# A two-block transformer kernel: norms between stages taken tile by tile, their scale moved into the transposing matrix or onto the logits, meta rows in column groups

## The chip, the cores and the metric

The kernel runs on one core of a Trainium2 chip. The metric is device time in microseconds, the median of several executions. Nothing but this one program runs on the core; there is no communication.

## The reference, cut to what matters

All tensors are fp32. A sequence of 256 rows of 1024 numbers goes through two blocks. The first has 16 learned meta rows ahead of the sequence.

```python
def first_block(x, meta_tokens, ...):
    h = _layer_norm(jnp.concatenate([meta, x], axis=1), ln0_g, ln0_b)
    p = h @ w_in + b_in
    u_s5, q, k, v, o_pre, i_pre, f_pre, g_s5, g_m = _split_columns(p)
    y_s5 = _s5_mixer(u_s5, ...)                      # linear recurrence over the rows
    z = jax.nn.gelu(y_s5) @ s5_w_glu
    y_s5 = z[..., :D_MODEL] * jax.nn.sigmoid(z[..., D_MODEL:])
    qk = jax.nn.silu(_causal_depthwise_conv(jnp.concatenate([q, k], axis=-1), ...))
    hm = _mlstm_mixer(q_h, k_h, v_h, i_pre, f_pre)   # four heads, gated linear attention
    hm = _head_norm(hm, m_norm_g)
    y_m = (jax.nn.sigmoid(o_pre) * hm) @ m_w_out
    mix = jax.nn.sigmoid(g_s5) * y_s5 + jax.nn.sigmoid(g_m) * y_m
    h = _layer_norm(ALPHA * h + mix @ w_o, ln1_g, ln1_b)
    ff = jnp.square(jax.nn.relu(h @ w_up + b_up)) @ w_down
    h = _layer_norm(ALPHA * h + ff, ln2_g, ln2_b)
    return h[:, N_META:]

def second_block(x, ...):
    h = rmsnorm(x, attn_norm)
    proj = h @ w_in
    # block attention and a gated delta rule, each 512 columns wide
    x = x + jnp.einsum('bse,ed->bsd', mix, w_out)
    h = rmsnorm(x, ffn_norm)
    y = hierarchical_moe(h, ...)   # top group of 4, two of its 8 experts, 32 experts in all
    return rmsnorm(x + y, final_norm)
```

`rmsnorm(x, gain)` is x / sqrt(mean(x * x) + eps) * gain, row by row; `_layer_norm` subtracts the row's mean first and has a gain and a bias.

## The kernel before, in words

The five engines' programs are written out by hand in `build`: one function each for SyncE (`sp`), TensorE (`pe`), ScalarE (`act`), VectorE (`dve`) and GpSimd (`pool`). An engine runs its list in order and waits on semaphores; no scheduler moves anything. `full(name)` and `filled(name)` are the signal that a product stands in its PSUM bank and the wait for it, `read(name)` and `drained(name)` the same for the bank's emptying. `bank_plan` deals the eight banks round robin in the order in which TensorE's products are listed; a product waits in `free` until its bank's last user has been read. Weights come through a ring of four slots of 2 MB (`stream_plan`) on SyncE's queue, each slot loaded again when the products that read it are through.

Rows are kept in two forms: `tokA` and `tokB` with 128 tokens on the partitions (two tiles, m = 0, 1, of 1024 columns), and `hT`, transposed, eight tiles t of 128 channels by 256 tokens (272 with the meta rows). Each norm is made on the token form, and TensorE transposes the result by a product with the identity.

The order of the work around the change is:

- **Start.** VectorE takes the layer norm's statistics of both tiles and of the meta rows (`layer_stats`, L1372 to L1387), one root on ScalarE for all three, then scales (L1396, L1399); TensorE transposes per t the meta rows and both tiles (L436, L438).
- **First block.** Products u, the state-space input, q and k, the gates' columns `if`, then v and o in token form. v has six products (L471 to L476): for each half of its 1024 columns the 16 meta rows, tile 0 and tile 1, each with 8 slices of the contraction and 512 output columns. ScalarE copies them into `vaug`, GpSimd adds the bias. Then gates g (`gates(0, 8)`), y (L500, four groups of 32 output rows), g again, z (GELU of y in, L517), the four heads, `oT`, `ym`, and the four products of w_o (L565), k = 2n + m for tile m and half n of the columns, in the order 0, 1, 2, 3. VectorE adds them to `tokA`.
- **Into the FFN.** `normalised` (L1617): four statistics, one root for both tiles, two scalings into `tokB`. `transposed("h1T", 2)` (L574 to L583) waits for both tiles. ScalarE drains each t into `hT` and copies it again into `xs` as its high part (fp32r); VectorE subtracts to get the low part (`lo`, L1631). Each FFN product is made of three with high and low parts (`three`, L590 to L594). Four products of a zero tile (L588) open banks 4 to 7, in which all the down products are summed over 16 chunks of the hidden width; the chunks run in a loop of four per turn. GpSimd meanwhile applies the layer norm's gain and bias to `tokA` (L2088 to L2090).
- **Out of the FFN.** The sums are added to `tokA` (L1674), layer norm with gain and bias on VectorE (L1679, L1680), squares on ScalarE (L1173), and `rms` (L1685) scales both tiles into `tokB` before `transposed("x2T", 3)`.
- **Second block.** Products `gab`, `gqkv` and so on, attention, delta rule, four products of w_out (L810 to L833), then the same `mean_square`, `rms` and `transposed("x3T", 4)`, the router's logits (L835 to L838), the choice of experts on VectorE, sums of counts (L842 to L846), the gathering of rows (L854), and the experts in pairs.

## Time and profile before

| | us |
|---|---|
| median of 3 runs | 1061.64 |
| lowest, highest | 1061.44, 1064.36 |
| the profiled execution | 1061.8 |
| its span on the core | 1060.2 |
| TensorE busy in the span | 971.4 |
| VectorE busy | 541.0 |
| ScalarE busy | 315.0 |
| GpSimd busy | 92.3 |
| TensorE's granted clock, mean over the span | 0.964 |

The span runs from the first to the last instruction; the 1.6 us between it and the execution's own time lie around it. Busy shares say which engine has the most work, not which one the end waits for; for that one reads the waits and the chain. A product in fp32 leaves two matmul records, a transpose and an fp32r product one, and the length of a record is a latency: records overlap, so what one costs in a row of its like is the distance between starts. The granted clock is 1.00 for 2.4 GHz and 0.50 for 1.2 GHz.

### The profile page before, as it was taken

How to read it: one execution, taken by the hardware profiler on the slowest of the kernel's cores; microseconds unless marked ns; L12 is line 12 of the kernel's file. 1: busy time of each engine (PE TensorE's matmuls, PEld its weight loads, DVE VectorE, ACT ScalarE, POOL GpSimd, SP SyncE). 2: the span in 40 equal slices, each digit the busy share in tenths (PEclk: the TensorE clock that was granted, in tenths of full speed). 3: DMA queues.
4: the chain of work that ended last, by engine and by line, in shares of the span. 5: the costliest groups of instructions: out<-in, count | busy, mean ns of one | idle time of the engine just before them, and what ended most of it. 6: DMA issues, size and time to landing. Idle time of an engine off the chain costs nothing.

```text
span 1060.2 us, 12426 instructions
## 1 busy us (share of the span) xinstructions
PE 971.4 (92%) x4731; PEld 672.4 (63%) x4731; DVE 541.0 (51%) x1088; ACT 315.0 (30%) x590; POOL 92.3 (9%) x135
## 2 busy tenths in 40 slices
PE   4999999999996999999669999977968999999996
PEld 3773468867834999999558876865455444444442
DVE  6599998146216555555434486673331233323334
ACT  4412013222004444444241413532033222222212
POOL 5801110000006000000000000000000000000000
PEclk9999999999997999999979999997968999999998
DMA  9532244332342455455404424020054999999972
GB/s 364 217 104 108 105 159 159 100 139 108 115 147 107 159 181 215 158 198 199 159 1 159 158 81 198 1 80 1 3 215 160 396 406 397 411 406 408 403 296 86
DMA packets 22495, 197.92 MB, mean 187 GB/s; under 512 B 2752, under 2 KB 2880, under 8 KB 4656
## 3 DMA queue, kind: packets, MB, share of 16 engines
q1 hardware_dynamic: 16128, 157.45, 38.7%
q0 software_dynamic: 6000, 38.72, 9.3%
q10 hardware_dynamic: 320, 1.11, 0.3%
q8 instruction: 31, 0.51, 0.2%
q14 instruction: 16, 0.13, 0.0%
HBM read 196.22 MB, written 1.05 MB: 186 GB/s over the span
## 4 chain that ended last, share of the span: by engine, by line
PE 84%; DVE 11%; ACT 3%; issue 1%; DMA 0%; ACTq 0%; DVEq 0%
PE bank L420 20%; PE bank L890 11%; PE bank L428 10%; PE bank L592 6%; PE bank L593 6%; PE bank L594 6%; PE bank L914 5%; PE bank L854 3%; PE bank L928 3%; PE bank L814 3%; DVE scan_region L1797 1%; DVE conv_region L1802 1%; DVE conv_region L1805 1%; PE bank L754 1%; DVE small L1376 1%
## 5 line engine op out<-in xcount | busy, mean ns | idle before, releaser
L420 PE MATMUL bank<-hT,weight_ring 128*128 128x256 f32 (+1 forms) x768 | 171.6, 385 | 0.0
L420 PEld LDWEIGHTS bank<-hT,weight_ring 128*128 128x128 f32 x768 | 146.6, 192 | 24.7 <-issue 2.1
L592 PE MATMUL bank<-split 128*128 128x256 f32 (+1 forms) x384 | 124.3, 324 | 6.5 <-DVE split L1631 6.5
L593 PE MATMUL bank<-split 128*128 128x256 f32 (+1 forms) x384 | 123.8, 323 | 0.0
L594 PE MATMUL bank<-split 128*128 128x256 f32 (+1 forms) x384 | 123.5, 322 | 0.0
L890 PE MATMUL bank<-weight_ring,gate_region 128*64 128x512 f32 x512 | 113.4, 595 | 0.0
L1631 DVE TENSOR_TENSOR split<-weight_ring,split 128x1024 fp32r<-128x1024 f32 x64 | 77.7, 1256 | 40.9 <-ACT split L1152 33.0
L428 PE MATMUL bank<-weight_ring,hT 128*128 128x512 f32 (+1 forms) x192 | 83.4, 593 | 0.0
L592 PEld LDWEIGHTS bank<-split 128*128 128x128 f32 x384 | 74.2, 193 | 12.7 <-issue 4.3
L593 PEld LDWEIGHTS bank<-split 128*128 128x128 f32 x384 | 74.3, 193 | 5.4 <-issue 0.2
L594 PEld LDWEIGHTS bank<-split 128*128 128x128 f32 x384 | 74.2, 193 | 5.2
L890 PEld LDWEIGHTS bank<-weight_ring,gate_region 128*64 128x64 f32 x512 | 35.4, 137 | 66.4 <-issue 64.3
L1949 DVE TENSOR_TENSOR tokA<-tokA,bank 128x512 f32<-128x512 f32 x56 | 36.0, 684 | 66.7 <-PE bank L928 66.7
L428 PEld LDWEIGHTS bank<-weight_ring,hT 128*128 128x128 f32 (+1 forms) x192 | 33.1, 174 | 48.6 <-issue 48.5
L2102 POOL DMA_DIRECT2D state_region<-in_experts_dn x32 | 16.9, 529 | 467.5 <-PE bank L914 235.2
L914 PE MATMUL bank<-state_region,uTp 128*64 128x512 f32 x240 | 54.8, 598 | 0.0
L1936 DVE TENSOR_TENSOR v_region<-v_region,bank 128x256 f32<-128x256 f32 x16 | 6.7, 420 | 91.3 <-ACT v_region L1291 91.3
L854 PEld LDWEIGHTS bank<-split 128*128 128x128 f32 x256 | 34.5, 199 | 16.7 <-issue 11.4
L1152 ACT ACTIVATE split<-weight_ring 128x1024 fp32r<-128x1024 f32 x32 | 32.2, 1052 | 38.8 <-PE bank L594 38.8
L854 PE MATMUL bank<-split 128*128 128x256 f32 x256 | 39.0, 299 | 3.0 <-ACT gate_region L1282 1.9
L1124 ACT ACTIVATE split<-weight_ring 128x1024 fp32r<-128x1024 f32 x32 | 32.0, 1050 | 28.9 <-DVE state_region L1606 28.9
L1652 DVE TENSOR_TENSOR state_region<-state_region 128x256 f32<-128x256 f32 x32 | 13.6, 426 | 45.9 <-ACT state_region L1143 45.6
(440 smaller groups left out, 1396.9 us busy)
## 6 DMA issues: line engine op xcount, KB each, us to landing
weight_ring<-in_stream SPq DMA_DIRECT2D x42, 2048.0 KB, 7.7
weight_ring<-in_experts_gu SPq DMA_DIRECT2D x64, 1024.0 KB, 8.8
state_region<-in_experts_dn POOLq DMA_DIRECT2D x32, 1024.0 KB, 8.2
state_region<-in_ln_g POOLq DMA_DIRECT2D x3, 512.0 KB, 4.9
state_region<-in_ln_b POOLq DMA_DIRECT2D x3, 512.0 KB, 6.0
tokA<-in_x ACTq DMA_DIRECT2D x2, 512.0 KB, 4.4
conv_region<-in_b_in POOLq DMA_DIRECT2D x1, 1024.0 KB, 13.0
out<-tokB SPq DMA_DIRECT2D x2, 512.0 KB, 2.7
```

What stands on the lines that cost most here:

```text
L420: last = nc.tensor.matmul(o, w[:, k, c0:c0 + P], xT[:, k, n0:n1], start=(k == 0), stop=(k == nk - 1))
L428: last = nc.tensor.matmul(o, xT[:, k, n0:n1], w[:, k, :], start=(k == 0), stop=(k == nk - 1))
L592: nc.tensor.matmul(o, l(HI), r(HI), start=start, stop=False)
L593: nc.tensor.matmul(o, l(HI), r(LO), start=False, stop=False)
L594: return nc.tensor.matmul(o, l(LO), r(HI), start=False, stop=stop)
L854: last = nc.tensor.matmul(o[:, QUAD * k:QUAD * (k + 1)], xts[:, h, m, (2 * c + k) * P:(2 * c + k + 1) * P], ptok[:, b, m, :], start=(m == ...
L890: last = nc.tensor.matmul(o[CAP * j:CAP * (j + 1), :], xg[:, i // 2 % 2, k, P * (i % 2) + CAP * j:P * (i % 2) + CAP * (j + 1)], ring[:, (G ...
L914: last = nc.tensor.matmul(ps[2 + half][CAP * j:CAP * (j + 1), :], hidT[:, i % 2, P * k + CAP * j:P * k + CAP * (j + 1)], dnw[(2 * i + j) % ...
L1124: A(ups[:, i, HI, :, :].rearrange("p k n -> p (k n)"), ring[:, s, 1024 * i:1024 * (i + 1)], ACT.Copy)\
L1152: A(dns[:, i, HI, :], ring[:, (base + q) % SLOTS, 2048 + i * D:2048 + (i + 1) * D], ACT.Copy)\
L1631: return V.tensor_tensor(out_, whole, hi.bitcast(FP32), ALU.subtract)
L1949: V.tensor_tensor(part, part, ps[4 + half][:], ALU.add).then_inc(S["added_back"], 1)
```

## The change

It has five parts.

1. **Start.** Statistics, root, scaling and transposes go tile by tile; all of tile 0's eight transposes, then tile 1's, then the meta rows'.
2. **Meta rows of v.** The two products of 16 rows and 512 columns become one product "vm" in one bank: for each of 8 slices, four of 16 rows by 256 columns, one per head, on output partitions 32h to 32h + 15. It stands behind the four other v products, so both v slots of the ring are freed at its end. ScalarE copies it in four pieces, GpSimd adds the bias in four, and the meta rows of the gate columns, weights and products of head h move to the same partitions. On ScalarE the gates 4 to 7 are drained ahead of the wait for the convolution instead of behind it.
3. **Into the FFN.** The w_o products run in the order 0, 2, 1, 3, and each half's statistics are taken as soon as it is added. Root and scaling go per tile, and so do the transposes. The high part of `xs` is copied by VectorE, not ScalarE. The zero tile and its four products are gone; the first down product starts the sums. The first up product takes both halves m for each slice k. One turn of the FFN's loop is written out.
4. **Out of the FFN.** The last down product signals each half of each tile. Sums, statistics and layer norm go by tile, the norm as two fused operations with gain and bias. The RMS scale of a tile is multiplied into an identity (`rdiag`), and an fp32 product of `tokA` with it transposes and scales at once.
5. **Router.** w_out in the order 0, 2, 1, 3; the raw rows of `tokA` are transposed, tile by tile, right behind it. Four tiles are drained by VectorE, four by ScalarE. The RMS scale is applied to the logits (L1917 of the changed kernel) and where the tokens are split into high and low part.

```diff
@@ meta rows of v, TensorE @@
-            for k in range(6):
-                if k % 3 == 0:
-                    arrived("v", k // 3)
-                n0, n1 = spans[k % 3]
+            for k in range(4):
+                if k % 2 == 0:
+                    arrived("v", k // 2)
+                n0, n1 = spans[1 + k % 2]
                 o = free("v", k)
...
+            o = free("vm", 0)
+            for k in range(KT):
+                for h in range(HEADS):
+                    last = nc.tensor.matmul(o[meta_rows(h), 0:DV], hT[:, k, 0:META],
+                                            slot("v", h // 2, 512)[:, k, DV * (h % 2):DV * (h % 2 + 1)],
+                                            start=(k == 0), stop=(k == KT - 1))
+            last.then_inc(*full("vm", 0))
@@ into the FFN, TensorE @@
-            transposed("h1T", 2)
-            pe.wait_ge(*drained("h1T", KT - 1))
-
-            pe.wait_ge(S["zeros_ready"], 1)
-            for b in range(4, 8):
-                nc.tensor.matmul(ps[b][:], ident[:], zeros, start=True, stop=False)
+            def transposed(name, ready, x, scaled=None):
+                for m in range(TT):
+                    pe.wait_ge(S[ready], m + 1)
+                    for t in range(KT):
+                        o = free(name, t) if m == 0 else bank(name, t)
+                        part = x[:, m, t * P:(t + 1) * P]
+                        if scaled is None:
+                            ins = nc.tensor.transpose(o[:, m * P:(m + 1) * P], part, ident[:])
+                        else:
+                            ins = nc.tensor.matmul(o[:, m * P:(m + 1) * P], part, scaled[:, m, :], start=True, stop=True)
+                        if m == TT - 1:
+                            ins.then_inc(*full(name, t))
+            transposed("h1T", "h1_normed", tokB)
...
+            def ffn_first_up():
+                for k in range(KT):
...
+                    pe.wait_ge(S["x_split"], k + 1)
+                    for m in range(2):
+                        last = three(ps[m][:, 0:SEQ], lambda h: ups[:, k // 4, h, k % 4, m * P:(m + 1) * P],
+                                     lambda h: xs[:, h, k, :], k == 0, k == KT - 1)
@@ out of the FFN and router, TensorE @@
-            transposed("x2T", 3)
+            transposed("x2T", "x2_scale", tokA, rdiag)
...
-            transposed("x3T", 4)
+            transposed("x3T", "x3_ready", tokA)
@@ gates and the FFN's rows, ScalarE @@
+            gates(4, 8)
             act.wait_ge(S["conv_ready"], 1)
             sig = rawR[:, 0:8 * LEN]
             A(sig, convR[:], ACT.Sigmoid).then_inc(S["silu_ready"], 1)
-            gates(4, 8)
...
-                act.wait_ge(*drained("h1T", t))
-                A(xs[:, HI, t, :], hT[:, t, 0:SEQ], ACT.Copy).then_inc(S["x_hi"], 1)
@@ into and out of the FFN, VectorE @@
-            for k in range(4):
+            for k in (0, 2, 1, 3):
                 m, n = k % 2, k // 2
                 dve.wait_ge(*filled("wo", k))
                 part = tokA[:, m, 512 * n:512 * n + 512]
                 stt(part, part, ALPHA, bank("wo", k)[:], ALU.mult, ALU.add).then_inc(*read("wo", k))
...
+                half_stats(m, tokA[:, m, :], P, n)
+                if n:
+                    variance(m, P, "h1")
...
             for t in range(KT):
+                dve.wait_ge(*drained("h1T", t))
+                V.tensor_copy(xs[:, HI, t, :], hT[:, t, 0:SEQ]).then_inc(S["x_hi"], 1)
                 dve.wait_ge(S["x_hi"], t + 1)
                 lo(xs[:, LO, t, :], hT[:, t, 0:SEQ], xs[:, HI, t, :]).then_inc(S["x_split"], 1)
...
+            def second_norm(m):
+                dve.wait_ge(S["h2_var"], m + 1)
+                link(stt(tokB[:, m, :], tokA[:, m, :], mv3[:, m, 0:1], bcL[:, 0, :], ALU.subtract, ALU.mult))
+                inverse(m, "h2", m)
+                stt(tokA[:, m, :], tokB[:, m, :], rstd[:, m:m + 1], bcL[:, 1, :], ALU.mult, ALU.add)\
+                    .then_inc(S["row_tile_ready"], 1)
...
+            def diagonal(m):
+                inverse(2 + m, "x2", m)
+                V.tensor_scalar(rdiag[:, m, :], ident[:], rstd[:, 2 + m:3 + m], None, ALU.mult).then_inc(S["x2_scale"], 1)
...
+            add_sums(0)
+            second_norm(0)
+            add_sums(1)
+            diagonal(0)
+            second_norm(1)
+            diagonal(1)
@@ router, VectorE @@
+            for t in range(KT // 2):
+                dve.wait_ge(*filled("x3T", t))
+                V.tensor_scalar(hT[:, t, 0:SEQ], bank("x3T", t)[:, 0:SEQ], pcol[:, 1, 72 + t:73 + t], None, ALU.mult)\
+                    .then_inc(*read("x3T", t))
...
-                V.tensor_copy(lg2[:, m, :], bank("rt", m)[:, 0:NG + NE]).then_inc(*read("rt", m))
+                V.tensor_scalar(lg2[:, m, :], bank("rt", m)[:, 0:NG + NE], rstd[:, m:m + 1], None, ALU.mult)\
+                    .then_inc(*read("rt", m))
```

What TensorE has in a row around the v products before, from the gates' columns (`wif`) to y (L500); a row gives output, inputs and the output's shape:

```order
L467 MATMUL bank<-hT,wif 36x272 x8
L428 MATMUL bank<-weight_ring,hT 16x512 x8
L428 MATMUL bank<-weight_ring,hT 128x512 x16
L428 MATMUL bank<-weight_ring,hT 16x512 x8
L428 MATMUL bank<-weight_ring,hT 128x512 x48
L420 MATMUL bank<-hT,weight_ring 128x256 x64
L500 MATMUL bank<-state_region,cTt 32x256 x32
```

And with the change:

```order
L473 MATMUL bank<-hT,wif 36x272 x8
L433 MATMUL bank<-weight_ring,hT 128x512 x32
L486 MATMUL bank<-weight_ring,hT 16x256 x32
L433 MATMUL bank<-weight_ring,hT 128x512 x32
L425 MATMUL bank<-hT,weight_ring 128x256 x64
L513 MATMUL bank<-state_region,cTt 32x256 x32
```

The 16 instructions of 16 rows by 512 columns ahead of each half's tiles are gone, and 32 of half the width stand between v and o.

VectorE's list into the FFN before, from the sums of w_o (`tokA<-tokA,bank`) to the split of the transposed rows (`split<-hT,split`):

```order
L1370 SCALAR_TENSOR_TENSOR tokA<-tokA,bank 128x512 x4
L1376 BN_STATS small<-tokA 128x6 x4
L1379 BN_AGGR small<-small 128x2 x2
L1386 RECIPROCAL small<-small 128x2
L1620 TENSOR_SCALAR tokB<-tokA,small 128x1024 x2
L1631 TENSOR_TENSOR split<-weight_ring,split 128x1024 x2
L1631 TENSOR_TENSOR split<-hT,split 128x256 x8
```

And with the change, from the last sum on, up to the second of eight slices:

```order
L1406 SCALAR_TENSOR_TENSOR tokA<-tokA,bank 128x512
L1410 BN_STATS small<-tokA 128x6
L1415 BN_AGGR small<-small 128x2
L1420 RECIPROCAL small<-small 128x1
L1424 TENSOR_SCALAR tokB<-tokA,small 128x1024
L1420 RECIPROCAL small<-small 128x1
L1424 TENSOR_SCALAR tokB<-tokA,small 128x1024
L1671 TENSOR_TENSOR split<-weight_ring,split 128x1024 x2
L1684 CAST split<-hT 128x256
L1671 TENSOR_TENSOR split<-hT,split 128x256
L1684 CAST split<-hT 128x256
L1671 TENSOR_TENSOR split<-hT,split 128x256
```

Three of the four statistics have moved between the sums, and a copy stands ahead of each subtraction.

VectorE's list out of the FFN before:

```order
L1674 TENSOR_TENSOR tokA<-tokA,bank 128x512 x4
L1376 BN_STATS small<-tokA 128x6 x4
L1379 BN_AGGR small<-small 128x2 x2
L1386 RECIPROCAL small<-small 128x2
L1620 TENSOR_SCALAR tokB<-tokA,small 128x1024 x2
L1679 TENSOR_TENSOR tokA<-tokB,state_region 128x1024
L1680 TENSOR_TENSOR tokA<-tokA,state_region 128x1024
L1679 TENSOR_TENSOR tokA<-tokB,state_region 128x1024
L1680 TENSOR_TENSOR tokA<-tokA,state_region 128x1024
L1687 RECIPROCAL small<-small 128x2
L1689 TENSOR_SCALAR tokB<-tokA,small 128x1024 x2
```

And with the change, from the second tile's last sum on:

```order
L1717 TENSOR_TENSOR tokA<-tokA,bank 128x512
L1410 BN_STATS small<-tokA 128x6
L1415 BN_AGGR small<-small 128x2
L1420 RECIPROCAL small<-small 128x1
L1732 TENSOR_SCALAR state_region<-ident,small 128x128
L1406 SCALAR_TENSOR_TENSOR tokB<-tokA,small,state_region 128x1024
L1420 RECIPROCAL small<-small 128x1
L1406 SCALAR_TENSOR_TENSOR tokA<-tokB,small,state_region 128x1024
L1420 RECIPROCAL small<-small 128x1
L1732 TENSOR_SCALAR state_region<-ident,small 128x128
```

Behind the last sum there are two passes over 1024 columns where there were six, and the scaled identity (`state_region<-ident`) takes the place of the two scalings into `tokB`.

## Rows read from the trace of the kernel before

**Rows 1.** the page: busy time by engine, and the chain's share by engine

```profile
PE 971.4 (92%) x4731; PEld 672.4 (63%) x4731; DVE 541.0 (51%) x1088; ACT 315.0 (30%) x590; POOL 92.3 (9%) x135
...
PE 84%; DVE 11%; ACT 3%; issue 1%; DMA 0%; ACTq 0%; DVEq 0%
```

**Rows 2.** TensorE's waits: line and releaser, us in total, times, longest us

```profile
PE bank L580 <- DVE tokB L1689: 19.7, 2, 14.4
PE bank L436 <- DVE v_region L1399: 14.1, 1, 14.1
...
PE bank L592 <- DVE split L1631: 6.5, 2, 3.6
```

**Rows 3.** windows: PE, PEld, DVE, ACT, POOL busy (x), PEclk, DMA share, GB/s

```profile
779.00:790.00 11.00, 10.35 (x48) 10.21 (x48) 3.03 (x4) 6.84 (x12) 0.83 (x6) 0.50 0.52 217
```

**Rows 4.** the load of the first u weights, SyncE's queue: one line's view

```profile
L348 SPq DMA_DIRECT2D weight_ring<-in_stream x1: 328/328/328, 7.0 to 7.0; - x1
...
DMA to landing us min/median/max: 12.7/12.7/12.7
```

**Rows 5.** TensorE's timeline, start and y: start us, us, line, operation [idle before]

```profile
20.61 3.77 PE L420 MATMUL bank<-hT,weight_ring 128*128 128x272 f32 x9
...
176.86 3.74 PE L500 MATMUL bank<-state_region,cTt 128*32 128x256 f32 x64
180.53 14.08 PE L420 MATMUL bank<-hT,weight_ring 128*128 128x256 f32 x64
...
194.89 0.48 PE L420 MATMUL bank<-scan_region,weight_ring 128*128 128x256 f32 x1
```

**Rows 6.** TensorE by shape, 79.8 to 149.2 us: busy us, mean ns | idle

```profile
L428 PE MATMUL bank<-weight_ring,hT 128*16 128x512 f32 x32 | 14.1, 593 | 0.0
```

**Rows 7.** VectorE's timeline: the last step of the scan

```profile
162.62 0.42 DVE L1504 TENSOR_TENSOR state_region<-state_region,scan_region 128x256 f32<-128x256 f32 x1
```

**Rows 8.** ScalarE's timeline: the GELU ahead of z

```profile
183.82 1.96 ACT L1096 ACTIVATE scan_region<-scan_region 128x256 f32<-128x256 f32 x4 [3.03 <-DVE scan_region L1370]
```

**Rows 9.** TensorE's timeline into the FFN

```profile
321.59 3.67 PE L580 MATMUL bank<-ident,tokB 128*128 128x128 f32 x16 [5.80 <-DVE tokB L1620]
329.25 6.20 PE L588 MATMUL bank<-state_region,ident 128*128 128x512 f32 x8 [3.98 <-ACT hT L1133]
```

**Rows 10.** VectorE's timeline into the FFN

```profile
315.83 0.69 DVE L1370 SCALAR_TENSOR_TENSOR tokA<-tokA,bank 128x512 f32<-128x512 f32 x1 [6.18 <-PE bank L428]
316.65 2.47 DVE L1376 BATCH_NORM_STATS2 small<-tokA 128x6 f32<-128x512 f32 x4
...
320.00 1.53 DVE L1620 TENSOR_SCALAR tokB<-tokA,small 128x1024 f32<-128x1024 f32 x2
...
326.02 7.90 DVE L1631 TENSOR_TENSOR split<-hT,split 128x256 fp32r<-128x256 f32 x8
```

**Rows 11.** the same eight subtractions: ns min/median/max, first and last start

```profile
L1631 DVE TENSOR_TENSOR split<-hT,split x8: 410/413/2565, 326.0 to 331.4; 128x256 fp32r<-128x256 f32 x8
```

**Rows 12.** GpSimd's timeline into the FFN

```profile
331.30 2.34 POOL L2088 TENSOR_TENSOR tokA<-tokB,state_region 128x1024 f32<-128x1024 f32 x1
```

**Rows 13.** ScalarE's timeline: the ReLU of the first up products

```profile
341.34 0.47 ACT L1143 ACTIVATE state_region<-bank,pcol 128x256 f32<-128x256 f32 x1 [2.40 <-PE bank L594]
```

**Rows 14.** TensorE's timeline out of the FFN

```profile
539.49 3.43 PE L580 MATMUL bank<-ident,tokB 128*128 128x128 f32 x16 [14.38 <-DVE tokB L1689]
```

**Rows 15.** VectorE's timeline out of the FFN

```profile
535.05 1.23 DVE L1680 TENSOR_TENSOR tokA<-tokA,state_region 128x1024 f32<-128x1024 f32 x1
```

**Rows 16.** ScalarE's timeline ahead of the router

```profile
775.37 1.06 ACT L1173 ACTIVATE tokB<-tokA 128x1024 f32<-128x1024 f32 x1 [15.00 <-DVEq L1838]
```

**Rows 17.** TensorE's timeline, transposes and logits of the router

```profile
779.62 3.68 PE L580 MATMUL bank<-ident,tokB 128*128 128x128 f32 x16 [5.30 <-DVE tokB L1689]
783.09 6.88 PE L428 MATMUL bank<-wr,hT 128*128 128x36 f32 x32
```

**Rows 18.** VectorE's timeline in the router

```profile
796.66 0.22 DVE L1890 TENSOR_TENSOR scan_region<-scan_region,bank 128x64 f32<-128x64 f32 x1 [1.45 <-PE bank L846]
```

285 lines of the change are left out of this document (146 added, 139 removed).

## The prediction

> **What bounds the kernel now.** The page comes first: TensorE is busy 971.4 of 1060.2 us and the chain that ended last lies on it for 84% [rows 1]. It is therefore worth asking of each edit only two things: does it take records off TensorE, or does it shorten one of the few places where TensorE idles? The view of TensorE's waits lists those places: the start (14.1 us), the first transposes after an RMS norm (19.7 us, twice, the longer one 14.4), and the first FFN products (6.5 us) [rows 2]. The timelines of TensorE, VectorE and ScalarE at these places then tell who releases it. The last view is the granted clock, since behind an idle stretch TensorE ran at 0.50, its 1.2 GHz level [rows 3].
>
> I work against the profiled execution: 1061.8 us, of which the span is 1060.2. The median of the runs is 1061.64, so the two bases differ by less than 0.2 us. A measurement of this kernel can tell about 0.3%, 3.2 us, from no change.
>
> **The start: 0.5 us.** Norms and transposes tile by tile let the transposes begin some 3 us earlier than 14.11. But the weights of the next product were issued at 7.0 and took 12.7 us, so they are there at 19.7, and the first u product ran at 20.61 [rows 4, 5]. The gain cannot exceed 0.9. The nine records there run at 3.77 / 9 = 0.42 us, against 0.22 later [rows 4, 5]; if that slow stretch ends at the same moment whatever was done in it, work begun 0.9 earlier is worth half. I take 0.5; the ends are 0.4 and 0.9.
>
> **Values of the meta rows: 10.1 us.** Two products with 16 output rows, 32 records, leave TensorE for 14.1 us by their latencies [rows 6]; by the spacing of starts it is 13.7. They become 32 products of 16 rows and 256 columns, 64 records, in four column groups. The nearest row is the y product: also 32 products and 64 records in four column groups of 256 columns, and it takes 3.74 us (3.67 between starts) [rows 5]. Gain 13.7 - 3.7 = 10.0 to 10.1. The other end is that groups do not overlap: 64 records at the 0.22 of the ordinary 256-column product [rows 5] are 14.1, gain nothing. I take the y row, since shape and grouping are the same; what differs is only how many rows a group has, 16 or 32.
>
> Does the gain pass on? The product behind is y, which started at 176.86 and would now start at 166.3; VectorE finished the scan at 163.0 [rows 7], so there is no wait. The gate products behind y ended at 180.53 + 14.08 = 194.6 [rows 5] and z followed 0.3 later; now z would be due at 184.35. ScalarE's GELU, its input, ended at 185.8 and had itself waited for VectorE [rows 8]: VectorE, not TensorE, sets this chain, and it moves forward only by the 0.5 of the start. On ScalarE the sigmoid of the convolution stands ahead of the GELU and waits for VectorE too. The second half of the gates is moved ahead of that wait; otherwise TensorE would stop for banks. So z waits 185.2 - 184.35 = 0.9. Beyond z there is cover. **Loss 0.9** (0 to 2). The eight small copies and adds that are added on ScalarE and GpSimd lie in stretches where these engines idle.
>
> **Into the FFN: 2.0 us.** Before, VectorE added the last product at 315.83, took four statistics in 2.47, normalised both tiles in 1.53, and TensorE transposed from 321.59; only then came ScalarE's drain, and four products that open banks, from 329.25 for 6.2 us [rows 9, 10]. Now only one tile's last half of statistics (0.62) and one norm (0.77) lie behind the last product, about 318.55, and the second tile follows at 319.4. Transposes run from 318.6 and, since the pause is 2.8 rather than 5.8 us, mostly at full clock; the opening products are gone from TensorE. But they were not the last term. That is the split of the transposed rows on VectorE, which ended at 326.0 + 7.9 = 333.9 [rows 10]. It has now eight copies more on the same engine, 8 x about 0.3 = 2.4, plus the start that is 3 us earlier, and GpSimd's two affine passes, which hold VectorE up: of the eight subtractions six take 0.41 and two 2.56 [rows 10, 11], and the last, a long one, begins at 331.4 as a tensor_tensor of GpSimd has begun (331.30, 2.34) [rows 12]. I lay the new order over that pattern: two weight subtractions to about 323 to 326, then pairs of copy and subtraction of about 0.75, broken three times by 2.2, which ends at 337.5. The first up product now takes both halves of its columns per slice, so that only six records are left behind the last slice: end about 339.3, where before the second half of the columns ran out at 341.3, when ScalarE's ReLU took it [rows 13]. Gain 2.0. Without any hold-up by GpSimd the split ends near 331 and the gain is 5; with one hold-up more it is -1. The next stretch follows the ReLU as before.
>
> The Trainium skill (SBUF — State Buffer, Who interferes with whom) says that copies can take the port pair shared with GpSimd and that the second comer is then blocked for its whole instruction. By that rule the added copies would also be held up, and the sum would be 3 us poorer; in this trace VectorE's two-input subtractions show such a hold-up (2.56 against 0.41), and of copies no row there tells.
>
> **Out of the FFN: 4.7 us.** Before, the last product ended 14.38 us ahead of 539.49, at 525.1 [rows 14]; sums, statistics, norm, gain, bias and scale followed for both tiles in a row. Now everything is by tile. First tile: sums at 522.5 to 523.1, statistics of one half 0.62, root, two fused passes of 1.23 by the nearest row, a tensor_tensor [rows 15], row ready 526.9; ScalarE's square 1.06 [rows 16] with its readout and root to about 528.5; VectorE is then in the second tile's sums and makes the scaled diagonal at 530.3. Second tile: statistics end at 529.9, the passes at 533.0, square and root 534.6, diagonal 535.0. The transposing is now a true product, two records for each where a transpose leaves one; 16 records took 3.43 behind the pause [rows 14], 0.214 each, so 8 products are 3.43. Tile 0 at 530.3 to 533.75 is hidden; tile 1 ends at 538.5 where it was 542.9. Gain 4.4 at the lower clock, 6.0 at the upper. I take 4.7, range 3.5 to 6.5.
>
> **Router: 7.8 us.** Before, ScalarE squared both tiles behind the last sum, from 775.37, and TensorE transposed the scaled rows from 779.62 for 3.68 and then ran 32 logit records for 6.88, all at 0.50 [rows 3, 16, 17]. Now the raw rows are transposed as each tile arrives: tile 0 inside the last product's shadow from 774.35, tile 1 to 776.6; the drain of eight banks is shared by VectorE and ScalarE, 0.43 each, so the logits of tile 0 can end at 778.7 and of tile 1 at 780.5 at the upper clock or 782.2 at the lower. The second tile's logits ended at 790.0. Gain 7.8 to 9.5. The root has to be there for the scaling of the logits: two squares from 775.4, root and reciprocal end near 778, before the first logits do. The subtraction that splits the second tile of tokens (1.23) moves behind the choice, into the 1.45 us in which VectorE waited for the counts [rows 18], so it costs nothing; if that cover were short by half, 0.6. I take 7.8 (6.5 to 9.5). Behind it the chain to the experts is the same, and these are bound by TensorE.
>
> **The sum.** 0.5 + 10.1 - 0.9 + 2.0 + 4.7 + 7.8 = 24.2 us. 1061.8 - 24.2 = 1037.6.
>
> **Rivals.** (a) The column groups of 16 rows do not run side by side. The sum loses 10.1 and gains back the 0.9: 1046.8. Against it stands the y row [rows 5]. (b) The added copies are held up by GpSimd as the subtractions are: the split ends at 340.5, the gain of 2.0 becomes a loss of 0.9, and the time is 1040.5. For it: the 2.56 of [rows 11]. (c) TensorE is idle for less at the two exits and stays at or comes back to the upper clock earlier: the upper ends, 6.0 and 9.5, with 0.5 at the FFN's entry: 1061.8 - 27.6 = 1034.2 or so. (d) It ends slower than before: the first up products come sparsely, in pairs of three behind each slice, and TensorE stays at the lower level far into the FFN. Each microsecond there at 0.50 costs half; 24.2 us are used up by 48 us and the result is slower by 3.2 from 55 us on. At 60 us: 1061.8 - 24.2 + 30 = 1067.6. Against it: the mean granted clock of the whole span was 0.964, which is (1 - 0.964) / 0.5 x 1060 = 76 us at the lower level in all, over a program with several such sparse stretches, the router's among them [rows 3].
>
> **How the numbers follow.** Forecast 1037.6, chance 0.58; (b) 0.19; (c) 0.15; (a) 0.05; (d) 0.02; within 0.3% 0.01, the milder part of (d) with some 45 us at the lower level. So faster 0.97, same 0.01, slower 0.02. The upper ends of the terms give 0.9 + 10.1 + 5 + 6.5 + 9.5 = 32, 1030; the lower ones 0.4 + 10 - 2 - 1 + 3.5 + 6.5 = 17.4, 1044.4. Not all ends come together, so the range is 1031 to 1044; it leaves out (a) and (d).
>
> **What would show it.** The meta product as one group of 64 records in under 4 us with the o products right behind; if it takes 14, (a). A wait of TensorE of about 1 us before z on GELU. VectorE's last split of the transposed rows 20 to 22 us after the last w_o product, copies of 0.3 (forecast) or some above 2 (b). TensorE's idle time after the last FFN product about 5 us, then a second pause of about 1.5. Logits of both tiles over 6 to 8 us after the last output product, not 16. The granted clock there tells (c). I would be wrong by most if the expert stage turned out to wait for weights when it starts 24 us earlier; its transfers start with the slots, so they move with it.

## The result, and the profile after

| | before | after |
|---|---|---|
| median of the runs, us | 1063.0 | 1043.32 |
| lowest, highest | 1061.44, 1065.05 | 1042.69, 1052.34 |
| the profiled execution | 1061.8 | 1042.98 |
| its span | 1060.2 | 1041.3 |

The ratio is 0.9831, 95% interval 0.9806 to 0.9857: shorter by 1.4 to 1.9%. The profiled execution gained 18.8 us where 24.2 were forecast. In most versions with the change, one execution or more took 8 to 11 us longer than the others; what is known of that stands with the order of the meta products.

The page after shows TensorE with less work and an unchanged share, and a chain that now runs through VectorE for 24% where it was 11 [rows 1]:

```profile
span 1041.3 us, 12517 instructions
...
PE 960.2 (92%) x4778; PEld 674.0 (65%) x4778; DVE 549.2 (53%) x1104; ACT 311.4 (30%) x583; POOL 92.3 (9%) x136
...
PE 69%; DVE 24%; ACT 3%; DMA 2%; issue 2%; ACTq 0%; DVEq 0%
```

Where TensorE waits after (line and releaser, us in total, times, longest us), against [rows 2]:

```profile
PE bank L605 <- DVE split L1671: 15.8, 5, 6.0
PE bank L441 <- DVE tokA L1424: 12.1, 2, 11.9
...
PE bank L598 <- DVE state_region L1732: 6.0, 2, 5.1
...
PE bank L425 <- DMA weight_ring<-in_stream: 2.4, 1, 2.4
...
PE bank L425 <- ACT scan_region L1135: 1.3, 1, 1.3
...
PE bank L570 <- DVE raw_region L1647: 1.1, 1, 1.1
```

The 19.7 us for a scaled tile are gone; 6.0 for the scaled identity (L598) stand in their place. But the wait for VectorE's split (L605) rose from 6.5 to 15.8. (In both sums 3.6 us are a wait at the last down product, which every version has.) That row is the first sign of the step that failed.

A table of starts places each microsecond. Every row is the start of the same work in both profiled executions:

| work | before | after | earlier by | this stage gained |
|---|---|---|---|---|
| first u product | 20.61 | 19.08 | 1.53 | 1.5 |
| y | 176.86 | 165.23 | 11.63 | 10.1 |
| z | 194.89 | 184.75 | 10.14 | -1.5 |
| last sum of w_o | 315.83 | 306.33 | 9.50 | -0.6 |
| first ReLU of the FFN's third chunk | 360.07 | 351.56 | 8.51 | -1.0 |
| end of the last FFN product | 525.11 | 517.44 | 7.67 | -0.8 |
| gab, first product behind x2 | 542.85 | 530.95 | 11.90 | 4.2 |
| last sum of w_out | 774.36 | 763.26 | 11.10 | -0.8 |
| first gathering product | 797.74 | 778.07 | 19.67 | 8.6 |
| first gate and up product | 804.60 | 785.75 | 18.85 | -0.8 |
| end of the span | 1060.2 | 1041.3 | 18.9 | 0 |

(The last FFN product's end is the start of the next one less the wait in front of it: 539.49 - 14.38 and 522.50 - 5.06.)

TensorE's timeline in the first block (start us, us, engine, line, operation, count and the idle before), against [rows 5, 6]:

```profile
106.36 3.65 PE L486 MATMUL bank<-weight_ring,hT 128*16 128x256 f32 x64
...
165.23 3.73 PE L513 MATMUL bank<-state_region,cTt 128*32 128x256 f32 x64
...
184.75 15.59 PE L425 MATMUL bank<-scan_region,weight_ring 128*128 128x256 f32 x71 [1.29 <-ACT scan_region L1135]
```

The meta product's 64 records take 3.65 us where the two products of before took 14.1, and z waits 1.29 for the GELU.

### The profile page after: what moved, and what is told of

Read it like the earlier page. It is cut to its first block, busy times and chain, and to the rows that moved or that the text cites. A ratio compares the mean times of both kernels' runs of the same rounds, so it can differ in the third digit from the quotient of the medians.

```text
span 1041.3 us, 12517 instructions
## 1 busy us (share of the span) xinstructions
PE 960.2 (92%) x4778; PEld 674.0 (65%) x4778; DVE 549.2 (53%) x1104; ACT 311.4 (30%) x583; POOL 92.3 (9%) x136
## 4 chain that ended last, share of the span: by engine, by line
PE 69%; DVE 24%; ACT 3%; DMA 2%; issue 2%; ACTq 0%; DVEq 0%
PE bank L425 14%; PE bank L921 11%; PE bank L605 6%; PE bank L606 6%; PE bank L607 6%; PE bank L945 5%; PE bank L433 4%; PE bank L885 4%; PE bank L959 3%; PE bank L845 3%; DVE scan_region L1546 1%; DVE scan_region L1844 1%; DVE split L1671 1%; DVE state_region L1548 1%; DVE conv_region L1406 1%
## 5 line engine op out<-in xcount | busy, mean ns | idle before, releaser
L605 PE MATMUL bank<-split 128*128 128x256 f32 (+1 forms) x384 | 127.0, 331 | 15.8 <-DVE split L1671 15.8
L606 PE MATMUL bank<-split 128*128 128x256 f32 (+1 forms) x384 | 126.3, 329 | 0.0
L607 PE MATMUL bank<-split 128*128 128x256 f32 (+1 forms) x384 | 126.0, 328 | 0.0
L605 PEld LDWEIGHTS bank<-split 128*128 128x128 f32 x384 | 76.9, 200 | 22.7 <-issue 13.6
L606 PEld LDWEIGHTS bank<-split 128*128 128x128 f32 x384 | 76.8, 200 | 5.2
L607 PEld LDWEIGHTS bank<-split 128*128 128x128 f32 x384 | 76.7, 200 | 5.4
L433 PE MATMUL bank<-weight_ring,hT 128*128 128x512 f32 x160 | 69.5, 593 | 0.0
L433 PEld LDWEIGHTS bank<-weight_ring,hT 128*128 128x128 f32 x160 | 30.2, 190 | 37.3 <-issue 37.2
L885 PEld LDWEIGHTS bank<-split 128*128 128x128 f32 x256 | 35.4, 204 | 16.7 <-issue 11.4
L1181 ACT ACTIVATE state_region<-bank,pcol 128x256 f32<-128x256 f32 x32 | 15.1, 474 | 70.2 <-PE bank L607 70.2
```

The lines of the kernel that those rows point to most:

```text
L433: last = nc.tensor.matmul(o, xT[:, k, n0:n1], w[:, k, :], start=(k == 0), stop=(k == nk - 1))
L605: nc.tensor.matmul(o, l(HI), r(HI), start=start, stop=False)
L606: nc.tensor.matmul(o, l(HI), r(LO), start=False, stop=False)
L607: return nc.tensor.matmul(o, l(LO), r(HI), start=False, stop=stop)
L885: last = nc.tensor.matmul(o[:, QUAD * k:QUAD * (k + 1)], xts[:, h, m, (2 * c + k) * P:(2 * c + k + 1) * P], ptok[:, b, m, :], start=(m == ...
```

## Into the FFN, read closely

VectorE's timeline behind the last sum at 306.33, against [rows 10, 11]. CAST is the copy that the change moved here:

```profile
314.13 2.42 DVE L1684 CAST split<-hT 128x256 fp32r<-128x256 f32 x1
...
317.74 0.28 DVE L1684 CAST split<-hT 128x256 fp32r<-128x256 f32 x1
...
318.39 1.03 DVE L1684 CAST split<-hT 128x256 fp32r<-128x256 f32 x1
319.45 2.54 DVE L1671 TENSOR_TENSOR split<-hT,split 128x256 fp32r<-128x256 f32 x1
321.92 2.45 DVE L1684 CAST split<-hT 128x256 fp32r<-128x256 f32 x1
...
325.54 0.28 DVE L1684 CAST split<-hT 128x256 fp32r<-128x256 f32 x1
...
328.26 0.28 DVE L1684 CAST split<-hT 128x256 fp32r<-128x256 f32 x1
328.58 0.43 DVE L1671 TENSOR_TENSOR split<-hT,split 128x256 fp32r<-128x256 f32 x1
```

GpSimd's timeline over the same stretch, against [rows 12]:

```profile
313.21 3.20 POOL L2155 TENSOR_TENSOR tokA<-tokA,state_region 128x1024 f32<-128x1024 f32 x1
316.50 2.77 POOL L2156 TENSOR_SCALAR tokA<-tokA 128x1024 f32<-128x1024 f32 x1
319.35 2.36 POOL L2154 TENSOR_TENSOR tokA<-tokB,state_region 128x1024 f32<-128x1024 f32 x1
321.80 2.42 POOL L2155 TENSOR_TENSOR tokA<-tokA,state_region 128x1024 f32<-128x1024 f32 x1
```

GpSimd's six passes run from 309.94 to 327.1. A copy behind them takes 0.28 (328.26), and beside them 2.42, 1.03, 2.45 and 1.02; a subtraction takes 0.43 and up to 2.54. The long copy at 321.92 begins 0.12 us behind GpSimd's addition at 321.80, which lasts 2.42. The split ends at 329.0, 22.7 us behind the last sum, where it was 18.1 before (333.9 - 315.83). The Trainium skill (SBUF — State Buffer, Who interferes with whom) says that copies can take the shared port pair and that the later comer is blocked for the whole instruction; these rows agree for copies beside GpSimd's two-input passes, at 2.45 against 0.28. Beside its one-input pass (316.50, and again from 324.31) they agree only in part: two copies that began inside it took 0.28 (317.74, 325.54), two others ended 0.15 us behind its end (1.03 at 318.39, 1.02 at 326.20).

Windows of the same kernel (length, busy time and count of PE, PEld, DVE, ACT and POOL, and then the granted clock, the DMA share and GB/s):

```profile
318.00:322.00 4.00, 2.86 (x12) 2.56 (x12) 3.93 (x5) 0.00 (x0) 3.84 (x3) 0.50 0.00 0
...
334.50:337.00 2.50, 2.50 (x12) 2.50 (x13) 2.50 (x3) 1.92 (x3) 0.00 (x0) 0.50 0.00 0
...
508.00:514.00 6.00, 4.75 (x11) 3.80 (x12) 2.49 (x3) 0.00 (x0) 0.00 (x0) 0.50 0.65 221
```

TensorE ran nearly all of its first up product at 0.50, while the slices came one at a time, and the second up product began at 0.50 as well. Between the two stand ScalarE's ReLUs and the next wait:

```profile
331.29 0.84 ACT L1181 ACTIVATE state_region<-bank,pcol 128x256 f32<-128x256 f32 x2 [17.08 <-PE bank L607]
```

```profile
334.48 0.55 PE L605 MATMUL bank<-split 128*128 128x256 f32 x1 [2.98 <-DVE split L1671]
```

Both halves' ReLUs now stand in a row (0.84); before, the first had its own place at 338.47 and only the second (0.47) lay behind the product. The second up product starts 28.2 us behind the last sum in both kernels (334.48 - 306.33 and 344.07 - 315.83). From there to its second ReLU it takes 8.7 us instead of 7.7: 27 of its 48 records stand 0.21 us apart, at the lower clock, where before it was 17.

The last down product was also at 0.50 for 508 to 514, where before a window from 519 to 522 was.

## Out of the FFN, and the router

TensorE's timeline out of the FFN, against [rows 14]:

```profile
522.50 3.78 PE L598 MATMUL bank<-state_region,tokA 128*128 128x128 f32 x16 [5.06 <-DVE state_region L1732]
527.24 3.78 PE L598 MATMUL bank<-state_region,tokA 128*128 128x128 f32 x16 [0.96 <-DVE state_region L1732]
530.95 3.93 PE L679 MATMUL bank<-hT,wif 128*36 128x256 f32 x16
```

The first pause is 5.06 and the second 0.96 us; each group of 8 products takes 3.78, where 3.43 was worked out.

At the router, against [rows 16, 17]:

```profile
764.01 1.42 PE L596 MATMUL bank<-ident,tokA 128*128 128x128 f32 x11 [0.23 <-DVE tokA L1881]
766.50 3.76 PE L433 MATMUL bank<-wr,hT 128*128 128x36 f32 x32 [1.07 <-DVE hT L1889]
...
778.07 6.75 PE L885 MATMUL bank<-split 128*128 128x256 f32 x32 [1.11 <-DVE split L1958]
```

```profile
766.50:770.00 3.50, 3.50 (x32) 3.50 (x32) 1.46 (x3) 3.48 (x5) 0.33 (x1) 1.00 1.00 424
...
778.00:783.00 5.00, 4.93 (x23) 4.94 (x24) 1.46 (x10) 1.68 (x4) 0.00 (x0) 0.50 0.00 0
```

The 32 logit records take 3.76 us at 1.00 where they took 6.88 at 0.50. The lower clock comes all the same, only later: behind the pause for the choice of experts the gathering products run at 0.50 for at least their first 5 us, where before it was 4 (797.74 to 802). From the first of them to the first gate product it is 7.7 us instead of 6.9: 0.8 us of the gain are lost again.

## The experiments

Each kernel is one edit of the changed kernel unless said otherwise. In the text, "behind the last sum" counts from the start of VectorE's last sum of w_o in that kernel's own profile.

**The changed kernel again.**

> The changed kernel as it is, beside the edits of it that follow, so that their differences are taken on one chip. 1042.7 to 1043.7 us, the profiled one about 1043.0 with a first ReLU of the FFN 25.0 us behind the last sum of w_o and the second up product starting 28.2 behind it.

1041.13 us median (1040.66 to 1051.95), ratio 0.9818 (0.9758 to 0.9878). By the table's stages this profile gained 1.4, 9.2, -1.4, -0.6, 0.1, 0, 4.3, -0.2, 8.6, -0.8 and 0, in all 20.5. Four of them differ by 0.6 to 1.1 from the profile above, though the kernel is the same: up to y (the 64 records of the first u products took 17.57 us, above 16.62), the FFN's entry (the third chunk's first ReLU 44.2 behind the last sum, as before, above 45.2), from there to the end of the last FFN product (165.0 us as before, above 165.9; of the eleven profiles with the change four have 165.8 or 165.9 and seven 165.0), and x2 to w_out. So a loss of 1 us in one of these stages, seen in one profile, can't be put down to the change. The entry of the FFN brought 0.1 us here and cost 1.0 above, instead of gaining 2.0.

**The order of the meta products.**

```diff
-            for k in range(KT):
-                for h in range(HEADS):
+            for h in range(HEADS):
+                for k in range(KT):
                     last = nc.tensor.matmul(o[meta_rows(h), 0:DV], hT[:, k, 0:META],
```

> Only the order of the 32 meta products is changed: all 8 slices of one head, then the next head, so that neighbours lie in the same column group. Theory (neighbours in different column groups run side by side): the group takes 64 x 0.214 = 13.7 us instead of 3.6, y starts 10 us later, the 1.3 us wait before z goes and the time is 1043.0 + 10.1 - 1.3 = 1051.8. Rival (a product with 16 output rows is short of itself): 3.6 us again and 1043.0.

1048.1 us median (1047.14 to 1058.14), ratio 0.9853 (0.9824 to 0.9881). The same 64 records, here and in the changed kernel:

```profile
106.23 11.45 PE L486 MATMUL bank<-weight_ring,hT 128*16 128x256 f32 x64
```

```profile
107.47 3.65 PE L486 MATMUL bank<-weight_ring,hT 128*16 128x256 f32 x64
```

11.45 against 3.65: with neighbours in the same column group the records stand 0.18 apart, with neighbours in different ones 0.057. The theory is right in kind and too high in size by 2.3 us; its 0.214 came from products of another shape. 7.8 more here less the 1.2 of the wait for GELU are 6.6; the medians differ by 7.0.

The profiled execution of this kernel is the long one of 1058.14. Most of its extra 10 us lies in the stage of the delta rule with its many short waits. A stretch of 23 us of that stage, first in the changed kernel, then in this one:

```profile
690.00:713.00 23.00, 17.83 (x129) 14.80 (x128) 16.59 (x36) 6.59 (x17) 0.00 (x0) 1.00 0.00 1
```

```profile
697.00:720.00 23.00, 17.83 (x92) 14.26 (x91) 12.62 (x28) 4.62 (x11) 0.00 (x0) 0.75 0.00 1
```

The mean clock is 0.75 instead of 1.00, and the stage from its first products to w_out took 107.2 us instead of 99.5. Another 1.5 lie in the expert stage (257.1 against 255.6). Both were seen in one more profile, below. What tips it isn't shown by any run.

**ScalarE makes the copies again.**

```diff
                 A(hT[:, t, 0:SEQ], bank("h1T", t)[:, 0:SEQ], ACT.Identity, bias=pcol[:, 1, 56 + t:57 + t],
                   scale=pcol[:, 1, 48 + t:49 + t]).then_inc(*read("h1T", t))
+                act.wait_ge(*drained("h1T", t))
+                A(xs[:, HI, t, :], hT[:, t, 0:SEQ], ACT.Copy).then_inc(S["x_hi"], 1)
...
-                dve.wait_ge(*drained("h1T", t))
-                V.tensor_copy(xs[:, HI, t, :], hT[:, t, 0:SEQ]).then_inc(S["x_hi"], 1)
```

> The eight copies that make the high part of the FFN's rows go back to ScalarE; nothing else. Theory (VectorE's copies were held up by GpSimd's affine passes as its subtractions are): VectorE's split ends about 18 us behind the last sum instead of 22.3, as in the kernel before, the second up product starts 2 to 3 us earlier, 1040.5. Rival (the hold-up falls on whatever VectorE has queued, so the copies only took what the subtractions would have): the split ends less than 1 us earlier and the time stays at 1043 within 0.5.

1038.35 us median (1032.98 to 1043.5), ratio 0.9773 (0.9717 to 0.983); two executions are near 1033 and two near 1043, so the median lies between them.

```profile
314.72 7.95 DVE L1673 TENSOR_TENSOR split<-hT,split 128x256 fp32r<-128x256 f32 x8
```

The split ends 15.8 behind the last sum instead of 22.7, sooner than the theory's 18, and the third chunk's first ReLU 37.0 behind it instead of 44.2: 7.2 us, and the profiled executions differ by 7.5 (1033.76 against 1041.28). 6.9 of the 7.2 are the split's earlier end. Moving the copies to VectorE was a loss by itself.

**GpSimd's passes later.** Two versions: behind the split of all eight slices, and behind the first chunk and cut into quarters.

```diff
@@ later @@
             pool.wait_ge(S["h1_normed"], TT)
+            pool.wait_ge(S["x_split"], KT)
@@ in the loop, in quarters @@
             pool.wait_ge(S["h1_normed"], TT)
+            pool.wait_ge(S["wdn_split"], 2)
             for m in range(TT):
-                link(G.tensor_tensor(tokA[:, m, :], tokB[:, m, :], bcL[:, 0, :], ALU.mult))
...
+                for c in range(4):
+                    cc = slice(256 * c, 256 * c + 256)
+                    link(G.tensor_tensor(tokA[:, m, cc], tokB[:, m, cc], bcL[:, 0, cc], ALU.mult))
...
```

> GpSimd's gain and bias passes on the first norm's rows wait until all eight slices are split; VectorE keeps the copies. Theory (GpSimd's passes are what holds VectorE up): no operation of 256 columns above 0.5 us, weight subtractions 1.25 each, the split ends 12 us behind the last sum instead of 22.3, the first ReLU moves 6 to 7 us forward and the time is 1036.5 to 1038 unless the passes, which then lie beside the FFN's own splits, hold those up by up to 4 x 2.3 us and TensorE waits for some of it. Rival (VectorE is slow here because it reads what ScalarE has just drained): the same long operations and 1043.

> GpSimd's gain and bias passes start once the FFN's first chunk is split and are cut into quarters of 256 columns, so that none lasts above 0.7 us. Theory (long passes are what holds VectorE up, and in the FFN's steady part VectorE has 40% idle): the split ends 11 us behind the last sum as in the kernel with later passes, the second up product starts 17 behind it instead of 18.8, TensorE does not stop in the steady part; 1.5 to 2 us less than 1033.3: 1031.5. Rival (any GpSimd pass beside the FFN's splits delays TensorE): 1034 or more, with waits of TensorE for VectorE's splits in the third and fourth chunk.

Later: 1033.34 us median (1031.39 to 1040.61), ratio 0.9727 (0.9677 to 0.9777). VectorE:

```profile
317.67 0.43 DVE L1671 TENSOR_TENSOR split<-hT,split 128x256 fp32r<-128x256 f32 x1
321.36 3.19 DVE L1692 TENSOR_TENSOR state_region<-state_region 128x256 f32<-128x256 f32 x2 [3.27 <-ACT state_region L1181]
...
326.75 2.87 DVE L1671 TENSOR_TENSOR split<-state_region,split 128x512 fp32r<-128x512 f32 x1
329.55 5.37 DVE L1671 TENSOR_TENSOR split<-weight_ring,split 128x1024 fp32r<-128x1024 f32 x2
```

No copy or subtraction of a slice is long now, and the split ends 11.0 behind the last sum. The passes fall on the first chunk's work instead: two squares take 3.19 where 0.8 is usual, a subtraction of 512 columns 2.87 instead of 0.69, and two of 1024 columns 5.37 instead of 2.35. The third chunk's ReLU comes 35.8 behind the last sum. In the loop and in quarters: 1030.89 us (1030.24 to 1039.13), ratio 0.9707 (0.9661 to 0.9753), and the ReLU 31.5 behind. One of GpSimd's pieces, and then two of VectorE's subtractions beside such pieces:

```profile
335.80 1.60 POOL L2158 TENSOR_TENSOR tokA<-tokA,state_region 128x256 f32<-128x256 f32 x1
```

```profile
333.89 2.91 DVE L1671 TENSOR_TENSOR split<-weight_ring,split 128x1024 fp32r<-128x1024 f32 x2 [0.52 <-ACT split L1163]
```

TensorE waits for the split 7.2 us in all instead of 15.8; 3.6 of either are the last down product's, and no other of the later chunks waits. GpSimd's own pieces stretch from 0.73 to 1.60, and two of VectorE's weight subtractions from 2.36 to 2.91: each holds the other up, but VectorE has time to spare there. The theory holds, and the rival of the version before it, that VectorE is slow because it reads what ScalarE has just drained, falls: the same reads take 0.28 and 0.43 with GpSimd idle. This version is faster than both kernels.

**The first up product's halves in turn**, in the last kernel.

```diff
                     pe.wait_ge(S["x_split"], k + 1)
-                    for m in range(2):
+                    for m in range(1):
                         last = three(ps[m][:, 0:SEQ], ...)
...
+                for k in range(KT):
+                    last = three(ps[1][:, 0:SEQ], ...)
+                last.then_inc(S["ffn_up"], 1)
```

> The kernel with GpSimd's passes in the loop and in quarters (1030.9), with the first up product's two halves of columns one after the other, as in the kernel before, instead of both per slice. Theory (taking both per slice hides the second half's 24 records behind VectorE's split): with a slice every 0.66 us and three records of 0.13 in it the first half ends with the split, the second follows for 3.1 us, where both per slice end about 0.8 behind the split: 1.5 to 2.5 us more, 1032.5 to 1033.5. Rival (the ReLU of the first half then overlaps, and the next up product waits for weights anyway): within 0.5 us of 1030.9.

1031.1 us median (1029.55 to 1032.86), ratio 0.9686 (0.9656 to 0.9716). By the median nothing; the third chunk's ReLU came 33.5 behind the last sum instead of 31.5, which is the 2 us expected, but the other profile had lost 3.4 us ahead of y, from 40 to 60 us at a clock of 0.74, of which 2.2 were left at the last sum, and this one hadn't. So the median does not tell the two apart and the profile supports the theory once.

**The kernel before with the passes in the loop.** The same edit of GpSimd's program as above, on the kernel before.

> The kernel before, with GpSimd's gain and bias passes behind the first chunk's split and cut into quarters; nothing else of the change. Theory (there the hold-up of VectorE lay beside ScalarE's 0.9 us per slice and the four products that open the banks, and only the change, which takes these away and gives VectorE the copies, put it on TensorE's path): VectorE's split ends 4 us earlier, the first up product still starts behind the opening products at about 335, and the time is 1063 to 1065, at most 1 us less than before. Rival (the hold-up always cost TensorE): 4 us or more below before.

1065.95 us median (1062.59 to 1067.46), ratio 1.0008 (0.9992 to 1.0023). VectorE, then TensorE:

```profile
323.97 2.36 DVE L1631 TENSOR_TENSOR split<-weight_ring,split 128x1024 fp32r<-128x1024 f32 x2
...
332.08 0.42 DVE L1631 TENSOR_TENSOR split<-hT,split 128x256 fp32r<-128x256 f32 x1 [0.48 <-ACT split L1136]
```

```profile
346.95 0.39 PE L592 MATMUL bank<-split 128*128 128x256 f32 x1 [2.87 <-DVE split L1631]
```

The split ends 14.3 behind the last sum instead of 18.1, and the next chunk starts 28.7 behind it instead of 28.2: nothing gained. There ScalarE's 0.9 us per slice and the opening products lay beside it. The same hold-up cost nothing before and, with the cover gone, 12.7 us after.

**ScalarE's gates behind the sigmoid again.**

```diff
-            gates(4, 8)
             act.wait_ge(S["conv_ready"], 1)
             sig = rawR[:, 0:8 * LEN]
             A(sig, convR[:], ACT.Sigmoid).then_inc(S["silu_ready"], 1)
+            gates(4, 8)
```

> ScalarE drains the gates 4 to 7 behind the sigmoid of the convolution again, as in the kernel before; the rest is the changed kernel. Theory (without the move TensorE stops for a bank): ScalarE comes to them only at about 177, y and the gates behind it stand from 166 on, TensorE waits some 5 to 9 us there, the 1.3 us wait before z is in it, and the time is 1041.1 + 4 to 8 = 1045 to 1049. Rival (z waits for GELU anyway, so whatever TensorE does before it is free): 1041 to 1042.

1048.57 us median (1047.06 to 1052.43), ratio 0.9857 (0.9826 to 0.9887). TensorE:

```profile
178.35 15.74 PE L425 MATMUL bank<-hT,weight_ring 128*128 128x256 f32 x64 [4.62 <-ACT gate_region L1122]
```

From y to z it took 24.5 us instead of 19.4, with a wait of 4.62 for the bank. ScalarE frees that bank here:

```profile
175.83 2.02 ACT L1131 ACTIVATE raw_region<-conv_region 128x2176 f32<-128x2176 f32 x1 [17.27 <-DVE conv_region L1406]
177.75 1.55 ACT L1122 ACTIVATE gate_region<-bank,pcol 128x256 f32<-128x256 f32 x4
```

The sigmoid waits for VectorE, and in the changed kernel it also starts at 176.0. So the moment at which the bank comes free doesn't hang on TensorE. This profile, too, had lost 3.7 us ahead of y at a clock of 0.74, but by these rows TensorE would have waited that much longer without the loss. z starts 8.7 us later (194.50 against 185.76), and 1.9 come back by the third chunk's ReLU. So the move is worth about 7 us, as the medians say (7.4), and the change needed it.

**Transposes instead of products with the scaled identity.**

```diff
-            transposed("x2T", "x2_scale", tokA, rdiag)
+            transposed("x2T", "x2_scale", tokB)
...
-                V.tensor_scalar(rdiag[:, m, :], ident[:], rstd[:, 2 + m:3 + m], None, ALU.mult).then_inc(S["x2_scale"], 1)
+                V.tensor_scalar(tokB[:, m, :], tokA[:, m, :], rstd[:, 2 + m:3 + m], None, ALU.mult).then_inc(S["x2_scale"], 1)
```

> Out of the FFN, VectorE scales each tile's rows in one pass (0.81) where the changed kernel scales the identity (0.29), and TensorE makes 8 plain transposes per tile, one record each, where it makes 8 products of two records. Theory (at the lower clock records set the end): 0.5 us more on VectorE, 3.78 less 1.9 on TensorE, so about 1.3 us shorter than the changed kernel, 1039.8. Rival (the clock rises by what TensorE has done, so shorter work leaves it low for longer): the products behind run longer at 0.50 and the time is 1041 within 0.5.

1049.27 us median (1047.86 to 1050.15), ratio 0.9854 (0.9832 to 0.9876).

```profile
526.73 1.97 PE L596 MATMUL bank<-ident,tokB 128*128 128x128 f32 x8 [3.24 <-DVE tokB L1732]
528.63 5.60 PE L679 MATMUL bank<-hT,wif 128*36 128x256 f32 x16
```

The transposes are shorter, 1.97 for a tile's eight, and gab starts sooner behind the last product, but gab then takes 5.60 where it took 3.64 to 3.93: TensorE stayed at 0.50. From the last FFN product to the end of gab it is 18.2 against 17.4 and 17.0 in the changed kernel's two profiles. That loss of 0.8 to 1.2 is the rival's. The other 7 us are not at this place: the profile has the delta rule at a low clock again (105.5 instead of 99.5 us) and 1.6 more in the expert stage, and all four executions were long. Whether the edit brings that about or merely met it stays open.

**Waiting for the root ahead of the router.**

```diff
+            pe.wait_ge(S["std_ready"], 3)
             transposed("x3T", "x3_ready", tokA)
```

> The raw rows ahead of the router are transposed only once the RMS root of both tiles is there (2.4 us later than in the changed kernel); nothing else is changed. Theory A (a wait costs itself): 2.5 us more, the logits at the upper clock, 3.8 us for 32 records. Theory B (the pause of about 2.5 us also brings the lower clock, as the pause of 5.3 us did before): 32 logit records in 6.9, so 2.5 + 1.7 + 3.1, 7 us more.

1045.32 us median (1045.06 to 1054.44), ratio 0.9846 (0.9797 to 0.9895).

```profile
763.47 2.38 PE L596 MATMUL bank<-ident,tokA 128*128 128x128 f32 x16 [2.33 <-ACT small L1308]
766.50 7.05 PE L433 MATMUL bank<-wr,hT 128*128 128x36 f32 x32 [0.65 <-DVE hT L1890]
```

A wait of 2.33 us costs 4.2 by the medians. The transposes still ran mostly at the upper clock (2.38), but the logits took 7.05 at the lower one: counted from the last sum of w_out they start 2.1 us later than in the changed kernel's second profile, take 3.3 more, and 0.9 comes back in the gathering, together 4.5. Theory B has the mechanism; it charged 1.7 for the transposes that did not come and missed what came back.

**The start, all together.**

```diff
-            for m in range(TT):
-                pe.wait_ge(S["x_normed"], m + 1)
+            pe.wait_ge(S["x_normed"], 3)
+            for m in range(TT):
                 for t in range(KT):
```

> At the start, TensorE transposes both tiles and the meta rows only once all three are normalised; the rest is the changed kernel. Theory (the weights' landing at about 19 sets the first u product): transposes from 14.0 to 18.6 or, at the lower clock, to 20.5; the first u product starts at most 1.5 us later than 19.1 to 19.3. Rival (transposing early is worth its 3 us): the first u product 2.5 to 3 us later.

One execution, 1043.68 us.

```profile
20.15 4.06 PE L425 MATMUL bank<-hT,weight_ring 128*128 128x272 f32 x9
```

Transposing 3.6 us later (15.46 instead of 11.87) moves the first u product by 0.9 to 1.1, from 19.08 or 19.25 to 20.15. In the changed kernel it waits 2.4 or 2.7 us for its weights, here not at all.

## Why the prediction came out as it did

The sign held, and the measured time lies at the upper edge of the range; the forecast was 24.2 us and 18.8 came, 20.5 in the changed kernel's second profile. By its own terms, the first profile's number ahead:

- **Start, 0.5: measured 1.5 and 1.4.** The mechanism was right, the weights set the end; they were there at 19.1 and 19.2 instead of 19.7. Of giving half back to the slow stretch, the first profile shows little (the u products took 16.62 us, before 16.37), the second most of it (17.57).
- **Values of the meta rows, 10.1: measured 10.1 and 9.2.** The product took 3.65 us in both; the second's 0.9 is in the u products just named. The order experiment shows that it is neighbouring column groups that overlap: 0.057 us per record against 0.18.
- **Loss before z, 0.9: measured 1.5 and 1.4,** of which a wait of 1.29 or 1.19, and then 0.6 more ahead of the `oT` transposes, where TensorE's wait for VectorE grew from 0.46 to 1.1. "Beyond z there is cover" was wrong by that.
- **Into the FFN, +2.0: measured -1.0 and +0.1.** This is the step that failed, and it failed in three places. First, the hold-up by GpSimd: I laid three of 2.2 us over the new order and put the copies at 0.3. Seven of the sixteen operations were held up, four copies (2.42, 1.03, 2.45, 1.02) and three subtractions (1.22, 2.54, 1.22), for 9.5 us in all instead of 6.6, so the split ended 22.7 behind the last sum instead of 21.7. (In the kernel before, too, three of the eight subtractions were long: five took 0.41, one 1.25 and two 2.56.) Second, "the next stretch follows the ReLU as before" did not hold. The first up product ran at 0.50, its ReLU came 25.0 behind the last sum, where 23.5 was forecast and 25.5 measured before, and with both ReLUs in a row the 0.5 left was gone: the second up product started at 28.2 as before. Third, I took the products to keep pace at the upper clock once the pause was short, and the second up product took 8.7 us instead of 7.7; in the second profile this loss is absent. Rival (b) had the mechanism, with the split's end at 24.7, 2.0 us too long. Three experiments (copies on ScalarE, passes later, passes in the loop) gain 7.2, 8.4 and 12.7 us at this place, by the third chunk's ReLU, so the change left more there than the whole term.
- **End of the FFN, not in the sum: -0.8 and 0.** The last down product lay at 0.50 for longer in the first profile only.
- **Out of the FFN, 4.7: measured 4.2 and 4.3.** The pauses were 5.06 and 0.96 where about 5 and 1.5 were forecast, and eight products took 3.78 instead of 3.43.
- **Router, 7.8: measured 8.6 in both,** between the 7.8 of the lower clock and the 9.5 of the upper. The logits ran at 1.00 and ended 7.0 us behind the last sum of w_out, where the upper-clock end was 6.1; TensorE had waited 1.07 for VectorE's drain. Not all of it was kept, as rival (c) would have it: 0.8 went in the gathering at the lower clock, in both profiles, and 0.8 or 0.2 had gone between x2 and w_out.

The sum of what the first profile shows is 1.5 + 10.1 - 1.5 - 0.6 - 1.0 - 0.8 + 4.2 - 0.8 + 8.6 - 0.8 = 18.9. Of the 5.3 us missing, 3.0 are the FFN's entry, 2.4 three stretches behind it that were longer (only the gathering's 0.8 repeats in full in the second profile), and 1.2 the two waits around z; the start (+1.0), the router (+0.8) and the FFN's exit (-0.5) give 1.3 back.

## What to carry to other kernels

When an edit removes work from the bounding engine and shortens a chain on a second one, ask who shares a resource with the second; here GpSimd's 17 us of passes were free for as long as something slower stood beside them (moving them in the kernel before gained nothing), and cost 12.7 us when nothing did. Cutting them into quarters and starting them a chunk later gained 10 us, more than the change's start and its FFN entry and exit together. The small products for a few rows were cheap here because neighbours in the order go to different column groups (3.65 us); in the other order the same products took 11.45.

## What the runs showed of the hardware that was not expected

- A copy of 256 columns on VectorE: 0.28 us alone, 2.42 and 2.45 beside a two-input pass of GpSimd, 0.28 or 1.03 beside a one-input pass. GpSimd's pieces of 256 columns: 0.74 alone, 1.60 beside VectorE's subtractions.
- 16-row products of 256 columns: 0.057 us per record over four column groups in turn, 0.18 in one group after the other.
- A wait of 2.33 us ahead of the transposes turned the next 32 logit records from 3.76 to 7.05 us, while the transposes themselves took 2.38 for 16 records.
- TensorE's granted clock differed between executions of nearly the same program at places that the edits did not touch: 0.74 or 1.00 from 40 to 60 us (3.4 us by the start of y), and 0.75 or 1.00 for 23 us of the delta rule (7.7 us over the stage). No run here tells what decides it.
